# A two-stack transformer on one core: the z projection of the mixers issued one tile ahead of the small products on TensorE

**Profiler page.** One profiled execution on the slowest core, in us unless ns is written; L12 is line 12 of the kernel. 1 busy time (PEld: TensorE's weight loads), 2 busy tenths in 40 slices (PEclk: granted clock), 3 DMA queues, 4 the chain that ended last, 5 costly groups with the idle time before them and its releaser, 6 DMA issues.

```text
span 2442.6 us, 31326 instructions
## 1 busy us (share of the span) xinstructions
PE 2338.7 (96%) x12330; PEld 1946.9 (80%) x12330; DVE 1668.9 (68%) x2727; ACT 1002.3 (41%) x1569; POOL 31.5 (1%) x65
## 2 busy tenths in 40 slices
PE   7999999999999999999988999999999999988998
PEld 4888867866677888887868999767788888768998
DVE  7776567445368887778668777787676465686665
ACT  3332222236443322333654555565431232455543
POOL 0000000010000000000000000000000000000000
PEclk9999999999999999999999999999999999999999
DMA  8355434461253445343404556211345444223554
GB/s 348 105 209 206 174 138 180 173 228 73 72 193 115 147 157 189 136 152 115 147 23 138 183 187 188 70 60 52 101 143 204 164 173 172 91 87 104 190 178 133
DMA packets 99418, 360.31 MB, mean 148 GB/s; under 512 B 11128, under 2 KB 14584, under 8 KB 97352
## 3 DMA queue, kind: packets, MB, share of 16 engines
q1 hardware_dynamic: 94888, 341.46, 40.0%
q0 software_dynamic: 4384, 16.86, 2.0%
HBM read 350.94 MB, written 5.24 MB: 146 GB/s over the span
## 4 chain that ended last, share of the span: by engine, by line
PE 78%; DVE 12%; ACT 5%; issue 3%; DMA 1%; SPq 1%; DVEq 0%; ACTq 0%
PE PS L596 61%; PE PS L624 3%; PE PS L797 3%; DVE w_lo L1869 3%; PE PS L1012 2%; ACT w_hi L1228 2%; PE PS L1203 1%; DMA raw<-in_weights 1%; DVE conv L2645 1%; PE PS L656 1%; ACT probs L1733 1%; PE PS L942 1%; PE PS L1127 1%; DMA ada_ring<-in_ada 1%; PE PS L813 1%
## 5 line engine op out<-in xcount | busy, mean ns | idle before, releaser
L1869 DVE TENSOR_TENSOR w_lo<-raw,w_hi 128x1024 fp32r<-128x1024 f32 (+1 forms) x456 | 543.9, 1209 | 313.1 <-ACT w_hi L1228 311.4
L1228 ACT ACTIVATE w_hi<-raw 128x1024 fp32r<-128x1024 f32 (+1 forms) x456 | 460.7, 1041 | 484.0 <-PE PS L596 446.7
L596 PE MATMUL PS<-h_hi,w_hi 128*128 128x256 f32 (+1 forms) x1472 | 481.5, 335 | 8.2 <-DVE h_lo L2261 4.5
L596 PE MATMUL PS<-h_hi,w_lo 128*128 128x512 f32 (+1 forms) x1416 | 476.1, 336 | 0.0
L596 PE MATMUL PS<-h_lo,w_hi 128*128 128x512 f32 (+1 forms) x1352 | 457.8, 339 | 0.0
L596 PEld LDWEIGHTS PS<-h_hi,w_hi 128*128 128x128 f32 x1472 | 273.6, 188 | 38.3 <-DVE w_lo L1869 4.6
L596 PE MATMUL PS<-hid_hi,w_hi 128*128 128x512 f32 (+1 forms) x864 | 289.6, 335 | 1.2 <-DVE w_lo L1869 1.2
L596 PEld LDWEIGHTS PS<-h_hi,w_lo 128*128 128x128 f32 x1416 | 266.9, 188 | 28.2
L596 PE MATMUL PS<-hid_hi,w_lo 128*128 128x512 f32 (+1 forms) x864 | 288.9, 334 | 0.0
L596 PE MATMUL PS<-hid_lo,w_hi 128*128 128x512 f32 (+1 forms) x864 | 288.7, 334 | 0.0
L596 PEld LDWEIGHTS PS<-h_lo,w_hi 128*128 128x128 f32 x1352 | 255.3, 189 | 28.3 <-issue 0.2
(11 more groups left out here) (424 smaller groups left out, 3709.5 us busy)
## 6 DMA issues: line engine op xcount, KB each, us to landing
raw<-in_weights SPq DMA_DIRECT2D x434, 512.0 KB, 4.5
ada_ring<-in_ada SPq DMA_DIRECT2D x176, 512.0 KB, 3.7
raw<-in_weights SPq DMA_DIRECT2D x22, 384.0 KB, 4.1
qk<-in_ada SPq DMA_DIRECT2D x4, 1024.0 KB, 11.4
xv<-in_ada SPq DMA_DIRECT2D x8, 512.0 KB, 12.6
m_hi<-h_spill POOLq DMA_DIRECT2D x4, 1024.0 KB, 8.2
wgt<-in_x SPq DMA_DIRECT2D x2, 1024.0 KB, 19.4
h_spill<-h_hi POOLq DMA_DIRECT2D x1, 2048.0 KB, 7.5
```

The source lines that it names most:

```text
L596: mm = pe.matmul(out, a, b, start=(k == 0 and i == 0), stop=(k == ph.k_tiles - 1 and i == 2))
L1228: act.activation(w_hi[:, s, 0:w], raw[:, s, 0:w], ACT.Copy).then_inc(sem("w_hi"), 1)
L1869: dve.tensor_tensor(w_lo[:, s, 0:w], raw[:, s, 0:w], w_hi[:, s, 0:w].bitcast(F32), ALU.subtract)\
```

**Old kernel.**

- median of 3 runs: 2440.23 us (2437.5 to 2440.26)
- profiled execution: 2444.34 us, span 2442.6 us
- PE busy, share of span: 2338.7 us, 96%
- PEld (weight loads, overlapping PE): 1946.9 us, 80%
- DVE busy: 1668.9 us, 68%
- ACT busy: 1002.3 us, 41%
- mean DMA rate: 148 GB/s
- chain that ended last, by engine: PE 78%, DVE 12%, ACT 5%, issue 3%

**Task.**

```python
hx = modulate(rms_norm(x, norm1_g[l]), mod_x[0], mod_x[1])
zx = jnp.split(hx @ w_in[l], N_PARTS, axis=-1)
...
def token_mixers(z, k1, k2, v, rope, lam, ...):
    a_val, a_gate, q, _, _, u, sv, bg, cg, xin = z
    y_a = conformer_conv(a_val, a_gate, conv_a_w, conv_a_b, ln_a_g, ln_a_b)   # 31 taps, layer norm, silu
    q1, q2 = qk_heads(q, rope)
    y_b = diff_attention(q1, q2, k1, k2, v, lam, lam_init, subln_g)           # 4 heads, two softmaxes each
    y_c = spatial_gating(u, sv, sg_ln_g, sg_ln_b, sg_w, sg_b)
    y_d = short_conv_mixer(bg, cg, xin, conv_d_w)
    return jnp.concatenate([y_a, y_b, y_c, y_d], axis=-1) @ w_out
```

**Change tried.** In the loop over the steps of the mixer the z tile of a step was issued at its head, and the small products of that step followed. Now the first tile (in layer 0 the first pair) is issued before the loop, and each step first issues the z tile of the next step and then its own small products. All small products thus come one z tile later in TensorE's order; nothing stands between the small products of the last two steps. No instruction is added or removed, and the orders of ScalarE, VectorE and the transfers are unchanged.

```diff
-                for i in Z_STEPS[l]:
-                    if l == 0 and i == 0:
-                        first_pair()
-                    elif l or i > 1:
-                        z_tile(i)
+                steps = Z_STEPS[l]
+                if l:
+                    z_tile(steps[0])
+                else:
+                    first_pair()
+                for i, following in zip(steps, steps[1:] + (None,)):
+                    if following is not None and (l or following > 1):
+                        z_tile(following)
                     if i == 0:
                         keys_and_values()
                     if i == 1:
```

**Predicted.** Neither mixer was bound by matmuls alone: TensorE and the VectorE/ScalarE softmax round alternate in setting the pace. Layer 0's 6 us off and layer 1's 6 us on sum to about zero: 2439.5 us, range 2431.5 to 2446.5.

**After the run.** New time over old: 1.0096, so slower.

The kernel became slower: 2463.28 us (2461.57 to 2465.53, 4 runs) against 2440.24 us (2437.5 to 2441.64, 4 runs), a ratio of 1.0096 with a 95% interval of 1.0079 to 1.0114. The profiled execution took 2461.57 us (span 2459.9 us).

The account below looks back on a forecast made before the run.

Parts of the forecast that it names:

- 6 us won in layer 0 of the mixer: Layer 0's mixer: 4 us off for the last z tile leaving the chain, 2 us more for splits in even steps.
- 6 us lost in layer 1: Layer 1's mixer: 9 us on for delayed scores, first rotations and statistics, against 3 us off at the tail.
- The mechanism: Layer 1, odd steps: scores stand behind a z tile whose second unit VectorE splits late; about 1 us delay.
- 1 to 2.5 us for each of four such steps, 6 in all: Layer 1, odd steps: delay of scores behind a z tile whose second unit is split after the even step's differences.
- Its price for half a tile, 1.4 us: Layer 1, odd steps: half a z tile, 1.4 us, must fit with the scores, 1.13 us, between split and maxima.
- The first rotations and the statistics of step 10, one tile later: Layer 1: both come a z tile later in the new order, 3 us on together.
- The last tile out of layer 1's end: Layer 1's tail: the last z tile leaves it, 2.87 us off.
- The last tile did leave the chain: Layer 0's end: the last z tile (6.56 us) runs while VectorE finishes the convolution; 4 us off.
- The 2 us for earlier splits: Layer 0, even steps: the split no longer waits for the copy of its z tile; 2 us off.
- The prediction's strongest case for slower, 2448 us: Layer 1: waits for weights chain with the transfers and cost 14 us against 6 off; slower by over 0.2% had chance 0.21.

**Why the prediction was wrong.**

The prediction gave no measurable change, 2439.5 us, from 6 us won in layer 0 of the mixer against 6 us lost in layer 1. The kernel took 2463.28 us against 2440.24.

The main cause, shown by experiment: in layer 1 the change puts a z tile (24 matmuls of the projection) in front of attention scores while that tile's weights have not all been split yet. VectorE splits their second half only after it has finished the softmax differences of the item before, and it then needs the scores behind the tile to go on. What had run side by side became one round: scores, softmax, split, half a tile, next scores. Layer 1 of the mixer grew from 100.1 to 117.7 us. With both halves split at the head of the step, the same order of TensorE took 104.0 us there, and the old order with those early splits 102.7: the order costs 17.6 us with late weights and 1.3 us with early ones, which is no more than two traces of the same code differ by (100.1 and 101.5 us). In time the new order takes 2463.28 us with late splits and 2445.15 us with early ones, the old order with early splits 2442.64 us.

Point by point:

- The mechanism was in the prediction, and its size was wrong. It gave "1 to 2.5 us for each of four such steps, 6 in all". From the starts of the maxima in the two traces the four rounds grew by 4.3, 2.8, 2.9 and 5.1 us, 15.1 in all. This is the step that failed. It left out two things: the clock (the next point; with filler matmuls that held it at 1.00 the four rounds grew by 8.1 us, inside the 4 to 10 us that four delays of 1 to 2.5 us span), and the first half of these tiles, which is split late as well. TensorE waited for splits eight times in layer 1, 16.1 us in all, against two times and 0.9 us before.
- Its price for half a tile, 1.4 us, was that of the full clock. TensorE waits 1.5 to 3.5 us for the second split, its granted clock in the half tile behind is 0.50 (the lower level, 1.2 GHz), and the half tile takes 2.9 us; the scores behind it take 1.4 to 2.0 us in three of the four rounds, where they took 1.06. With filler matmuls in those waits the clock stayed at 1.00, the half tile took 1.7 us, layer 1 111.7 us, and the kernel 2454.6 us.
- The Trainium skill, "TensorE: Matmul & The Clock Gate", section "What's actually happening", says that the gate sets the clock by how busy TensorE has been of late, at one of two rates. This trace agrees: 0.50 after the waits, 1.00 where filler took their place.
- Scores that could have run did not pass the tile: the exponentials that freed their bank had ended by 2148.8 us, the split came at 2152.2, and the scores began at 2155.1, behind the half tile. The Trainium skill, "PSUM — Partial Sum Buffer", section "Engine vs sequencer instructions", says that matmuls start and complete in program order; the trace agrees.
- The first rotations and the statistics of step 10, one tile later, were put at 3 us; they cost 1.9 and 1.7 us. With only the odd tile of each pair issued ahead, whose weights are split in time, this cost stood nearly alone: layer 1 took 104.7 us in a trace of one of the faster executions, and the kernel 2450.32, with executions in two groups (2443.4 to 2444.9 and 2449.5 to 2455.2 us) whose difference is not explained.
- The last tile out of layer 1's end was put at 2.9 us. The end, from the last maxima on, is 1.7 us shorter (34.2 against 35.9), but 1.0 us of this is the kernel's own ten filler matmuls there, 2.50 us at a granted clock of 1.00 against 3.50 us at 0.68. With filler added in the waits the tile was out of the end too, those ten took 3.63 us at 0.66, and the end took 35.9 us as before. So a gain from moving this tile is not shown.
- Layer 0 was put at 6 us won. In the trace it is 2.5 us shorter (176.2 against 178.7), and with layer 1 left in the old order the kernel took 2442.5 us, no different from before (2441.71), with an interval too wide to show 2.5 us. This term failed as well, by 3.5 us. The last tile did leave the chain, but VectorE's work up to 1677.3 us and 2.9 us of filler matmuls took its place. The 2 us for earlier splits did not come: the maxima behind the split of step 10 start at 1622.3 us after and 1622.7 before.
- The prediction's strongest case for slower, 2448 us, named waits for weights but counted 14 us for them.

Open: the two profiled spans differ by 17.3 us and the medians by 23.0. The traces hold the cause of the first figure; how the rest is spread over executions that have no trace was not settled. The traces do show that stretches which no run changed scatter by this much: layer 0's first z matmul starts between 1521.7 and 1528.5 us in the eight traces, and what follows layer 1's mixer takes 211.4 to 212.2 us in seven of them and 205.4 us in the eighth.

**What to carry to other kernels.**

Before work is moved ahead in an engine that runs in order, look up for each of its inputs when the other engine releases it, and what that other engine is waiting for at that time. If its next step needs something that now stands behind the moved work, the two engines stop overlapping, and a lookahead becomes a round trip. Move the release ahead with the work, and look up the granted clock behind such waits: here half a tile behind them took 2.9 us where 1.7 would have done.

**What the hardware showed that was not expected.**

- After waits of 2.8 and 2.0 us with half a tile (1.7 us) between them the granted clock stood at 0.50. Layer 1 before the change ran from 2140 to 2190 us at 1.00, with waits of up to 1.6 us.
- A filler matmul of 128 columns on 32-bit float operands took 0.22 us at the full clock, in two records, 0.11 us each; a matmul of 256 columns in the z tiles (fp32r) took 0.12 us.
- The same stream of matmuls behind layer 1's mixer ran at two rates, both at a granted clock of 1.00: 852 matmuls from 2300 to 2400 us before the change and 851 after it, 885 in the trace of the old order with early splits. What sets this rate is not shown.
